# Two more waits on SyncE at the end of the kernel: when the four loads of expert outputs may start

**Profile.** One profiled execution on the slowest core, in us unless ns is written; L12 is line 12 of the kernel. 1 busy time (PEld: TensorE's weight loads), 2 busy tenths in 40 slices (PEclk: granted clock), 3 DMA queues, 4 the chain that ended last, 5 costly groups with the idle time before them and its releaser, 6 DMA issues.

```text
span 1673.1 us, 25783 instructions
## 1 busy us (share of the span) xinstructions
PE 1446.6 (86%) x8754; PEld 594.6 (36%) x8755; DVE 776.7 (46%) x1147; ACT 360.4 (22%) x827; POOL 109.4 (7%) x188
## 2 busy tenths in 40 slices
PE   3868896878788878999999999999998898999991
PEld 2433342345433343333333333333333333333330
DVE  2689878998797454422322322322322322322236
ACT  3212212332321221311211211221221221221122
POOL 0000002001000001200100000000000000000000
PEclk8989995689989879999999999999999999999996
DMA  9566888998999887999999999999999999999996
GB/s 325 195 202 221 281 297 289 339 321 280 336 277 311 288 362 312 383 411 413 428 428 415 428 416 392 418 411 404 421 413 405 415 405 392 426 397 408 412 393 239
DMA packets 128189, 598.56 MB, mean 358 GB/s; under 512 B 21292, under 2 KB 21306, under 8 KB 102922
## 3 DMA queue, kind: packets, MB, share of 16 engines
q1 hardware_dynamic: 109632, 560.21, 85.4%
q10 hardware_dynamic: 8634, 20.00, 3.4%
q0 software_dynamic: 9856, 17.50, 2.9%
HBM read 589.36 MB, written 26.92 MB: 368 GB/s over the span
## 4 chain that ended last, share of the span: by engine, by line
PE 44%; DMA 17%; DVE 1%; issue 1%; ACT 0%; ACTq 0%; DVEq 0%; SPq 0%
PE pair L1607 17%; DMA wts<-in_w_down 16%; PE bank L1644 14%; PE bank L1627 7%; PE bank L1655 3%; PE bank L1599 1%; PE bank L1725 1%; DVE v_ring L2311 1%; DMA h_tok<-h_rows,v_tok 0%; DVE v_ring L1774 0%; PE bank L1744 0%; ACT x_in L1230 0%; ACTq L1255 0%; DVE q_b L1774 0%; ACT x_in L1226 0%
## 5 line engine op out<-in xcount | busy, mean ns | idle before, releaser
L1607 PE MATMUL pair<-wts,h_T 128*64 128x512 f32 x2016 | 446.3, 596 | 10.5 <-DMA wts<-in_w_gate_up 9.2
L2206 DVE TENSOR_SCALAR q_T<-pair 128x512 f32<-128x512 f32 x32 | 22.1, 692 | 567.1 <-PE pair L1607 567.1
L1607 PEld LDWEIGHTS pair<-wts,h_T 128*64 128x64 f32 x2016 | 139.6, 137 | 300.2 <-issue 277.4
L1644 PE MATMUL bank<-wts,k_T 128*64 128x512 f32 x1024 | 229.8, 601 | 2.9 <-issue 2.9
L1777 DVE TENSOR_TENSOR wts<-wts,q_b 128x1024 f32<-128x1024 f32 x128 | 157.7, 1232 | 23.3 <-DMA wts<-in_cache_k 17.6
L1780 DVE TENSOR_REDUCE sc<-wts 128x16 f32<-128x1024 f32 x128 | 156.1, 1220 | 4.4
L1218 ACT ACTIVATE h_T<-bank 128x512 f32<-128x512 f32 x66 | 35.9, 595 | 500.4 <-PE bank L1599 500.4
L1644 PEld LDWEIGHTS bank<-wts,k_T 128*64 128x64 f32 x1024 | 71.6, 139 | 143.5 <-issue 141.6
L1627 PE MATMUL bank<-wts,h_T 128*32 128x512 f32 x1024 | 116.3, 595 | 0.0
L1655 PE MATMUL bank<-wts,k_T 128*32 128x256 f32 x1024 | 69.2, 420 | 40.2 <-DMA wts<-in_w_down 40.2
L1314 PE MATMUL pair<-wts,h_T 128*8 128x128 f32 (+1 forms) x480 | 92.5, 463 | 12.3 <-ACT h_T L925 6.4
(11 more groups left out here) (362 smaller groups left out, 1417.2 us busy)
## 6 DMA issues: line engine op xcount, KB each, us to landing
wts<-in_w_gate_up SPq DMA_DIRECT2D x126, 2048.0 KB, 20.3
wts<-in_w_down SPq DMA_DIRECT2D x64, 2048.0 KB, 21.2
wts<-in_cache_k SPq DMA_DIRECT2D x256, 256.0 KB, 3.7
v_ring<-in_cache_v SPq DMA_DIRECT2D x160, 256.0 KB, 3.9
wts<-in_cache_v SPq DMA_DIRECT2D x96, 256.0 KB, 3.9
wts<-in_w_in SPq DMA_DIRECT2D x5, 2048.0 KB, 24.1
wts<-y_rows SPq DMA_DIRECT2D x4, 2048.0 KB, 24.8
wts<-in_w_out ACTq DMA_DIRECT2D x8, 512.0 KB, 5.9
```

The costliest lines, as they stand in the source:

```text
L1607: m = nc.tensor.matmul(PS[part][64 * half:64 * half + 64, :], lhs[:, 0:64], rhs[:, part * F + half * 512:part * F + half * 512 + 512], sta ...
L1644: m = nc.tensor.matmul(PS[4][64 * n:64 * n + 64, :], act_T[0][:, k, 64 * c:64 * c + 64], chunk[c][:, k, n * 512:(n + 1) * 512], start=(c = ...
```

**Timings so far.**

- median of 3 runs: 1674.91 us (1673.55 to 1677.04)
- the profiled execution's own time: 1674.81 us
- its span in the trace: 1673.1 us
- PE busy: 1446.6 us, 86%
- DVE busy: 776.7 us, 46%
- ACT busy: 360.4 us, 22%
- moved by DMA: 598.56 MB, mean 358 GB/s

**Task.**

```
logits = h @ router_w + router_b
top_vals, top_idx = lax.top_k(logits, 4)            # 4 of 32 experts for each token
gates = softmax(top_vals)
gu  = xb @ w_gate_up[e] + b_gate_up[e]              # for each block of tokens of an expert e
g   = minimum(gu[:, :1024], 7); u = clip(gu[:, 1024:], -7, 7)
act = (u + 1) * g * sigmoid(1.702 * g)
ys  = act @ w_down[e] + b_down[e]
y[token] = x2[token] + sum over its 4 experts of gate * ys
```

**Patch.** SP gets two more waits in the loop that reads `y_rows` back. Ahead of u = 0 it waits for `last_full[1]` at 16, the landing of the second half of the last expert's w_down; u = 1 is issued behind it. Ahead of u = 2 it waits for `x2_added` at 16, the landing of the first of the two additions by DMA; u = 3 is issued behind it. The load of the sample tokens' rows, ahead of all four, keeps its place.

```diff
                 r, m = row0[TAIL[u]], rows_of(TAIL[u])
                 c, used = (3, E) if u == TILES else ((2, E), (3, E), (4, E - 1), (5, E - 1))[u]
                 sp.wait_ge(w_used[c], used)
+                if u == 0:
+                    sp.wait_ge(last_full[1], 16)
+                if u == 2:
+                    sp.wait_ge(x2_added, 16)
                 sp.dma_start(out_rows[u][0:m, :],
                              y_rows[r * TOPK:(r + m) * TOPK, :].rearrange("(p k) n -> p (k n)", k=TOPK)
                              ).then_inc(y_loaded[u], 16)
```

**Predicted.** Only the last 55 us counted, a chain through TensorE, ScalarE and VectorE. The last Y load, landing at 1661.3 against an allowed 1658.5, adds 2.8 us to 1674.81: 1677.6 us, range 1673.5 to 1681.0.

**Outcome.** The kernel needs nearly the same time, 0.26% more.

The changed kernel takes 1679.94 us (median of 20 runs, 1674.37 to 1684.28), the kernel before 1675.12 us (20 runs, 1672.16 to 1679.46). The ratio is 1.0026 with a 95% interval of 1.0018 to 1.0034: some 4.4 us (the medians themselves lie 4.8 us apart), just over the 0.2% that I had named as what can be told from no change, and the interval reaches to both sides of it. The forecast was 2.8 us, inside 0.2%, with a range of 1673.5 to 1681.0 us; the measured median lies in the range, near its upper end.

What follows compares the result with a forecast made beforehand.

Steps and rivals of the forecast that it cites:

- the 0.38 of slower: Whole kernel: chance 0.38 that the change makes it slower beyond the 0.2% (3.35 us) bound.
- the 0.56 of no change: Whole kernel: chance 0.56 that the time stays within the 0.2% (3.35 us) bound.
- Issue of y0: On SP, the first of four Y-row loads waits for the last weights: issued at 1632.2 instead of 1618.7.
- Start of a Y load on idle engines: On the DMA engines, 0.9 us from issue to first bytes, plus 0.5 us for a slow beginning.
- First addition: POOL's first addition by DMA takes 12.5 us again, landing at 1647.3; lower bound 9.4 us, hence 1644.2.
- From its landing to y3: From the first addition's landing, the last two Y loads need 0.1 + 0.9 + 10.1 + 2.4 + 0.5 us, ending at 1661.3.
- Slack: Ahead of ScalarE's third multiplication, the last Y load may land as late as 1658.5, 2.5 us later than before.
- Hole in the product: TensorE's idle 1.08 us before and 1.15 us within the last down product might close, giving back up to 2.2 us.
- Hidden: Rival: first addition lands early, 9.7 us or less, and the last Y load stays within its slack; 1674.8 us, chance 0.22.
- The second addition carries the end: Rival: second addition needs over 14.4 us, so VectorE waits for x loads; 1680 to 1682 us, chance 0.18.
- Faster: Rival: the 1.08 and 1.15 us product holes close and the last Y load is hidden; 1672.6 us, chance 0.08.

Runs made afterwards that it cites:

- second profile of before: The kernel before, profiled again without any edit: 43.7 us from ScalarE's copy of the last transposes to the end.
- once more: The changed kernel, profiled again without any edit: 47.1 us from ScalarE's copy of the last transposes to the end.

**Why the prediction was right, and where it was off.**

The sign of the sum, its mechanism and the place are borne out: y3 held behind the first addition lands beyond its slack, ScalarE and VectorE follow in line, and nothing else decides. The likeliest case was inside 0.2%, though; by the measured ratio the outcome is the 0.38 of slower, not the 0.56 of no change. Of the signs that I had named for being wrong, one came true: the last matmul should have ended within 1 us of 1640.4, and it ended at +9.3, which is 1639.0 in the time of the kernel before. That did not move the end, so the time was right although this step was not. The other three signs (the first addition before 1644.5, y3 before 1658.5, VectorE waiting for an x load) stayed away. Step by step:

- **Issue of y0.** Forecast 1632.2 in the time of the kernel before; measured 1635.76 - 3.16 = 1632.6. Right.
- **Start of a Y load on idle engines.** I took 0.9 us to the first bytes and 0.5 for a slow beginning. y0 took 8.4 us for 2.1 MB, of which 5.0 are its bytes at 417 GB/s: 3.4 us, and y2 8.8 (3.8). The term that was mis-sized is the 0.9, read from the small x loads. y0 was covered all the same: it was there at 1641.0 of before's time, against VectorE's 1643.65. y1 only just was. I had it at 1643.2 to 1646.0; it was there at 1651.8 - 3.2 = 1648.6, and ScalarE came for it at 1652.37 - 3.16 = 1649.2. y2, forecast at about 1655, was there at 1652.1 + 8.8 - 3.2 = 1657.7, still inside y3's lateness.
- **First addition.** I took 12.5 us again, as if the first wait did not touch it; measured 14.0 and 12.9. This is a mis-sized term on the critical step, by 1.5 and 0.4 us. My lower bound of 9.4 us was the time of the second addition, but that was itself lengthened by the rest of y3; alone an addition takes 6.2 or 6.3 us. And I had named 12.5 as the top, where 14.0 was possible.
- **From its landing to y3.** Forecast 14.0 us (0.1 + 0.9 + 10.1 + 2.4 + 0.5), measured 14.7 and 14.6. The near agreement is partly luck, as two errors cancel: the loads by themselves take 13.5 instead of 11.6, and the second addition costs them 1.1 instead of 2.4.
- **Slack.** The edge of 1658.5 was right: in the profile after and in those with the first wait, the second wait and all four loads held back, the tail exceeds 43.4 us by the time that y3 is late over +28.8, within 0.6 us.
- **Hole in the product.** Put below nothing, at up to 2.2 us. The hole of 1.15 us (1.44 in the second profile of before) did close; the 1.73 us at the start stayed in all profiles. The instruction queue brings one piece of code in these microseconds. Before, it comes in the window 1634.5 to 1637, which is +4.8 to +7.3; after, in the window 1633.7 to 1637.6, +0.8 to +4.7. First the kernel before, then the changed one: packets, MB, share of 16 engines.

```profile
q8 instruction: 1, 0.02, 2.6%
```

```profile
q8 instruction: 1, 0.02, 1.4%
```

Neither kernel has a fetch in the window of the other. With the second wait alone, where Y loads run ahead of the mark again, the fetch lies in +4.8 to +7.4 as before, and a hole of 0.86 us is there. That late code makes the hole fits these profiles; no run moves the fetch alone, so it is argued, not shown.

- **The rivals.** Hidden: false, the addition took longer, not shorter. The second addition carries the end: it lengthened to 12.6 us (I had 12.5) and the x loads came at 1665.44, but VectorE never waited for one. Faster: the hole closed, and y3 stood in front of it.

So the lateness went from 2.8 to between 3.7 (once more) and 5.0 us (first profile, beyond my upper end of 4.7), mostly through the first addition and the start-up of the loads.

**What to carry to other kernels.**

A wait put in to give a transfer the DMA engines for itself should be charged twice: with the idle time of the engines until it is passed, and with everything that then starts at the same moment. Here, by the profiles, the two waits alone put the last load 0.4 and 1.6 us beyond a slack of about 2 us and both together 4.4, because delays on one chain add up and slack is spent once. The timed runs confirm the 4.4, not the split. Take the time of a small transfer only from a row with the same company: the same 0.27 MB took 6.3, 10.6, 12.5 and 14.0 us.

**What the runs showed of the hardware.**

- An adding indirect DMA of 0.27 MB takes 6.3 us on idle DMA engines and 12.5 to 14.0 beside loads with 16 KB rows. The Trainium skill (DMA: Bandwidth & Descriptors, Anatomy of one DMA, SWDGE path) gives a fit of 2.0 us plus bytes over 436 GB/s, by which an estimate would be 2.6 us; the measurement decides, and it is 6.3.
- A load of 2.1 MB that starts on idle DMA engines takes 8.3 to 8.9 us to landing, some 3.5 more than its bytes at the full rate; a second one queued behind it is there 5.8 us later beside the second addition (y3's multiplication 5.83 us after y2's) and 4.9 us later without it (1663.80 against 1658.92 us, with the second addition held behind y3).
- With the second wait ahead of y3, the granted clock of TensorE fell to 0.50, the lower of its two levels (1.2 and 2.4 GHz), just behind the start of the last down product at 1630.67 (0.74 over 1630 to 1632, 0.50 over 1632 to 1634, 0.91 over 1634 to 1636), and the product took 8.78 instead of 7.09 us. TensorE had stood idle for 1.74 us before it; before and after the change it had stood idle for 1.73 us and the clock stayed at 1.00. Nothing here tells why. The lateness of y3 hid it:

```profile
1632.00:1634.00 2.00, 2.00 (x8) 0.60 (x6) 0.00 (x0) 0.66 (x2) 0.44 (x1) 0.50 0.74 238
```
